# One tile of the RWKV mixing solved in two 64-row blocks, attended products with the values as weights, and GpSimd's block copies before its split

**Profiler page.** How to read it: one execution, slowest core, us unless ns; L and a number is a source line. 1 busy time by engine, 2 the same in 40 slices (tenths; PEclk the granted TensorE clock), 3 DMA queues, 4 the chain that set the end, 5 groups by cost and what they waited for, 6 DMA issues and landing times.

```text
span 1907.8 us, 31570 instructions
## 1 busy us (share of the span) xinstructions
PE 1806.3 (95%) x12559; PEld 1718.8 (90%) x12559; DVE 1032.6 (54%) x1282; ACT 469.0 (25%) x813; POOL 515.4 (27%) x318
## 2 busy tenths in 40 slices
PE   6999999999999938999979899999999999999998
PEld 5999999888989936888779899999999999999998
DVE  5977513777568835877769665444454444400000
ACT  4222233443322103454511222212112121100000
POOL 3222222221223402112112232223322332343322
PEclk8999999999999978999989899999999999999999
DMA  4121231343675583385453342333333232473221
GB/s 177 67 88 68 88 90 35 122 155 138 206 205 172 170 250 80 100 211 138 152 189 122 108 166 103 120 110 111 111 132 111 88 103 70 177 282 100 79 88 48
DMA packets 172495, 244.72 MB, mean 128 GB/s; under 512 B 60112, under 2 KB 129408, under 8 KB 171392
## 3 DMA queue, kind: packets, MB, share of 16 engines
q1 hardware_dynamic: 124744, 150.90, 25.3%
q10 hardware_dynamic: 47656, 92.46, 14.1%
HBM read 173.26 MB, written 88.87 MB: 137 GB/s over the span
## 4 chain that ended last, share of the span: by engine, by line
PE 85%; DVE 8%; DMA 3%; issue 2%; SPq 2%; ACT 1%; POOL 0%; ACTq 0%; DVEq 0%; POOLq 0%
PE bank L2056 51%; PE bank L2606 13%; PE bank L2140 4%; PE bank L2162 2%; PE bank L2524 2%; PE bank L2328 2%; DMA skc<-in_skc 1%; PE bank L2307 1%; PE bank L2076 1%; PE bank L2416 1%; PE bank L2422 1%; DVE nsum L1378 1%; PE bank L2316 1%; PE bank L2273 1%; PE bank L2208 1%
## 5 line engine op out<-in xcount | busy, mean ns | idle before, releaser
L2056 PE MATMUL bank<-ahi,whi 128*128 128x344 f32 x1776 | 574.3, 323 | 0.8 <-ACT vst L889 0.6
L2056 PE MATMUL bank<-ahi,wlo 128*128 128x344 f32 x1776 | 567.5, 320 | 0.0
L2056 PE MATMUL bank<-alo,whi 128*128 128x344 f32 x1776 | 566.9, 319 | 0.0
L735 POOL TENSOR_SCALAR whi<-wraw 128x1024 fp32r<-128x1024 f32 x130 | 151.7, 1167 | 1162.6 <-PE bank L2056 814.6
L2056 PEld LDWEIGHTS bank<-ahi,whi 128*128 128x128 f32 x1776 | 333.7, 188 | 10.9 <-issue 8.4
L2056 PEld LDWEIGHTS bank<-alo,whi 128*128 128x128 f32 x1776 | 333.7, 188 | 1.5 <-issue 1.4
L2056 PEld LDWEIGHTS bank<-ahi,wlo 128*128 128x128 f32 x1776 | 333.7, 188 | 0.0
L737 POOL TENSOR_TENSOR wlo<-wraw,whi 128x1024 fp32r<-128x1024 f32 x130 | 319.7, 2459 | 10.9
L1982 DVE TENSOR_TENSOR ug<-bank,nrs 128x344 f32<-128x344 f32 x132 | 67.9, 515 | 231.1 <-PE bank L2056 230.1
L2606 PE MATMUL bank<-hhi,whi 128*128 128x344 f32 x528 | 168.2, 320 | 1.7 <-DVE yst L2039 1.1
L2606 PE MATMUL bank<-hhi,wlo 128*128 128x344 f32 x528 | 168.0, 319 | 0.0
(11 more groups left out here) (329 smaller groups left out, 2952.5 us busy)
## 6 DMA issues: line engine op xcount, KB each, us to landing
wraw<-in_wst SPq DMA_DIRECT2D x136, 512.0 KB, 3.5
hloT<-hlo_st ACTq DMA_DIRECT2D x22, 516.0 KB, 2.8
hlo<-hloT ACTq DMA_DIRECT2D x22, 516.0 KB, 10.4
gT<-stage ACTq DMA_DIRECT2D x16, 516.0 KB, 3.6
nq<-nqs SPq DMA_DIRECT2D x16, 512.0 KB, 3.4
nq<-nq SPq DMA_DIRECT2D x16, 512.0 KB, 4.5
out_qkT<-stage ACTq DMA_DIRECT2D x12, 516.0 KB, 3.0
gring<-gT ACTq DMA_DIRECT2D x12, 516.0 KB, 4.2
```

Source lines behind the costliest of these rows:

```text
L735: nc.gpsimd.tensor_scalar(whi[:, s], wraw[:, s], 1.0, 0.0, ALU.mult, ALU.add).then_inc(sem("w_hi"), 1)
L2056: last = pe.matmul(out[:, 0:PC], wpart[a][:, s, k], by[b][:, k, n * PC:(n + 1) * PC], start=(k == 0 and (a, b) == (0, 0)), stop=(k == KD - ...
```

**Timings so far.**

| what | us |
|---|---|
| device time, median of 3 | 1905.37 |
| device time of the profiled execution | 1909.9 |
| its span | 1907.8 |
| before the mixing loop, 0 to 680.3: TensorE busy, granted clock | 652.55, 0.99 |
| tile 0, 680.3 to 745.7: TensorE busy, granted clock | 25.23, 0.69 |
| tiles 1 to 7, 745.7 to 950.4: TensorE busy, granted clock | 201.34, 1.00 |
| the rest, 950.4 to 1907.8: TensorE busy, granted clock | 927.15, 0.99 |
| tile 0: GpSimd's copy into `ti` starts / into `tt` ends | 721.36 / 723.5 |
| tile 1: GpSimd's copy into `ti` starts, released by the DMA into `tb` | 731.87 |

**Reference program.**

```python
def step(S, inp):                      # RWKV-7, per token and head, 64 x 64 state
    r_t, w_t, k_t, v_t, na_t, nb_t = inp
    sa = jnp.einsum('bhij,bhj->bhi', S, na_t)
    S = S * w_t[:, :, None, :] + sa[..., None] * nb_t[:, :, None, :] + v_t[..., None] * k_t[:, :, None, :]
    return S, jnp.einsum('bhij,bhj->bhi', S, r_t)
...
    o = jnp.einsum('bqhj,bqjhd->bqhd', jnp.exp(scores - lse[..., None]), vg)   # attention, 64-wide heads
```

**Change tried.** The join to the 128 x 128 inverse goes, and with it `ti` and its copy. Two 64-row blocks of u are solved in turn instead: the first with the upper 64 x 64 inverse, then a product of N's lower left block with it is added to the bank of g, then the second with the lower inverse. The attended products take the values as weights, which gives the output with channels on partitions; ScalarE copies it into `ot` and two transposes per unit bring it back (`token_major`). The first half of `nq` is held twice (`nq0`), the order of the parts within a tile changes, and GpSimd copies the blocks of tiles 0, 1 and 2 ahead of the two splits. Cut to its core:

```diff
             def load_inverse(i):
                 if i:
-                    sp.wait_ge(sem("mm_x"), i)
-                    sp.wait_ge(sem("mm_join"), 3 * i)
-                    sp.wait_ge(sem("t_copied"), 2 * i)
+                    sp.wait_ge(sem("mm_join"), 2 * i)
+                    sp.wait_ge(sem("t_copied"), i)
                 for a in range(2):
                     for q in range(P // BL):
                         rows_ = slice(BL * q, BL * (q + 1))
                         sp.dma_start(tb[a][rows_, :, rows_], tb_d[a, :, q, i].rearrange("h j k -> j h k"))                            .then_inc(sem("tb_loaded"), 16)
-                sp.dma_start(nq[0][:], nq_d[i, :, :, 0]).then_inc(sem("nq0_loaded"), 16)
+                sp.dma_start(nq0[i % 2][:], nq_d[i, :, :, 0]).then_inc(sem("nq0_loaded"), 16)
             def load_last_products(i):
                 if i:
...
                         dst = dst[:, s].rearrange("p c (r i) -> p c r i", r=2)
                     nc.gpsimd.tensor_copy(dst, src).then_inc(sem("qz_ready"), 1)
+            def diagonal_blocks(i):
+                pool.wait_ge(sem("tb_loaded"), 16 * 8 * (i + 1))
+                if i:
+                    pool.wait_ge(sem("pe_tile"), step("mm_u2", i - 1))
+                else:
+                    pool.wait_ge(sem("u_dve"), U_DVE.index("z_out") + 1)
+                nc.gpsimd.tensor_copy(tt[:], tb[1][:]).then_inc(sem("t_copied"), 1)
+            for i in range(3):
+                diagonal_blocks(i)
+                pool.wait_ge(sem("t_copied"), i + 1)
             for s in range(2):
                 pool.wait_ge(sem("mm_piece"), 3 * B_RO - 3 + 3 * s)
                 split(B_RO // 2, s)
             pool.wait_ge(sem("w_split"), B_RO + 2)
-            def diagonal_blocks(i):
-                pool.wait_ge(sem("tb_loaded"), 16 * 8 * (i + 1))
-                if i:
-                    pool.wait_ge(sem("mm_x"), i)
-                else:
-                    pool.wait_ge(sem("u_dve"), U_DVE.index("z_out") + 1)
-                nc.gpsimd.tensor_copy(ti[:], tb[0][:]).then_inc(sem("t_copied"), 1)
-                if i:
-                    pool.wait_ge(sem("pe_tile"), step("mm_u", i - 1))
-                pool.wait_ge(sem("t_copied"), 2 * i + 1)
-                nc.gpsimd.tensor_copy(tt[:], tb[1][:]).then_inc(sem("t_copied"), 1)
-            for i in range(3):
-                diagonal_blocks(i)
-                pool.wait_ge(sem("t_copied"), 2 * i + 2)
             for u in range(8, 8 * G):
                 if u % 3 == 0 and u // 3 > 2 and u // 3 < NT:
                     pool.wait_ge(sem("qz_ready"), 2 * (u - 8))
                     diagonal_blocks(u // 3)
-                    pool.wait_ge(sem("t_copied"), 2 * (u // 3) + 2)
+                    pool.wait_ge(sem("t_copied"), u // 3 + 1)
                 side_by_side(u)
             pool.wait_ge(sem("qz_ready"), 16 * (G - 1))
...
                 nc.scalar.activation(pt[:, s, 1], bank[0][:].rearrange("p (h t) -> p h t", h=H), ACT.Copy)\
                     .then_inc(sem("a_pt_cur"), 1)
+            def attended(g, i, s):
+                u = 8 * g + 2 * i + s
+                act.wait_ge(sem("mm_att"), u + 1)
+                nc.scalar.activation(ot[:], bank[3 if u < 8 * G - 1 else 0][:, 0:2 * P].rearrange("p (c t) -> p c t", c=2), ACT.Copy)\
+                    .then_inc(sem("o_copied"), 1)
             def store(g, i, s):
                 u = 8 * g + 2 * i + s
...
                 attend(turned_weights, i, 0)
                 if before:
                     deviation(i - 1)
+                attend(attended, i, 0)
                 attend(weighed, i, 1)
                 attend(store, i, 0)
                 turned(i, 2)
-                act.wait_ge(sem("pe_tile"), step("mm_gv", i))
-                nc.scalar.activation(gv[:], bank[2][:], ACT.Copy).then_inc(sem("act_tile"), 1)
+                act.wait_ge(sem("pe_tile"), step("mm_w1", i))
+                nc.scalar.activation(gv[upper], bank[2][upper], ACT.Copy).then_inc(sem("act_tile"), 1)
                 attend(turned_weights, i, 1)
-                act.wait_ge(sem("pe_tile"), step("mm_u", i))
-                nc.scalar.activation(uu[:], bank[4][:], ACT.Copy).then_inc(sem("act_tile"), 1)
+                act.wait_ge(sem("pe_tile"), step("mm_u1", i))
+                nc.scalar.activation(uu[upper], bank[4][upper], ACT.Copy).then_inc(sem("act_tile"), 1)
+                act.wait_ge(sem("pe_tile"), step("mm_w2", i))
+                nc.scalar.activation(gv[lower], bank[2][lower], ACT.Copy).then_inc(sem("act_tile"), 1)
                 if i == NT - 1:
                     act.wait_ge(sem("or_loaded"), 32)
                     for n in range(2):
...
             def crossed_blocks(i):
-                dve.wait_ge(sem("mm_join"), 3 * i + 1)
+                dve.wait_ge(sem("mm_join"), 2 * i + 1)
                 for first, second in pairs_of:
                     src = bank[4][second, 0:RH * BL].rearrange("p (h x) -> p h x", h=RH)
...
             def joined_blocks(i):
-                dve.wait_ge(sem("t_copied"), 2 * i + 1)
-                dve.wait_ge(sem("mm_join"), 3 * i + 2)
-                for first, second in pairs_of:
-                    src = bank[2][second, 0:RH * BL].rearrange("p (h x) -> p h x", h=RH)
-                    nc.vector.tensor_copy(ti[second, :, first], src).then_inc(sem("join_ready"), 1)
-                dve.wait_ge(sem("t_copied"), 2 * i + 2)
-                dve.wait_ge(sem("mm_join"), 3 * i + 3)
+                dve.wait_ge(sem("t_copied"), i + 1)
+                dve.wait_ge(sem("mm_join"), 2 * i + 2)
                 for q, (first, second) in enumerate(pairs_of):
                     src = bank[2][0:BL].rearrange("p (h q x) -> p h q x", h=RH, q=2)[:, :, q]
                     nc.vector.tensor_copy(tt[first, :, second], src).then_inc(sem("join_ready"), 1)
-            def crossed(i):
-                dve.wait_ge(sem("mm_x"), i + 1)
-                nc.vector.tensor_copy(xx[lower, :, upper], bank[2][lower].rearrange("p (h t) -> p h t", h=RH))\
-                    .then_inc(sem("x_ready"), 1)
-            def joined(i):
-                dve.wait_ge(sem("mm_tt"), i + 1)
-                nc.vector.tensor_copy(tt[upper, :, lower], bank[2][upper].rearrange("p (h t) -> p h t", h=RH))\
-                    .then_inc(sem("tt_ready"), 1)
+            def solved(i):
+                dve.wait_ge(sem("pe_tile"), step("mm_u2", i))
+                nc.vector.tensor_copy(uu[lower], bank[4][lower]).then_inc(sem("u2_ready"), 1)
             def scores(g, i, s):
                 u, prev = 8 * g + 2 * i + s, has_previous(g, i, s)
...
             def attended(g, i, s):
                 u = 8 * g + 2 * i + s
-                dve.wait_ge(sem("mm_att"), u + 1)
-                nc.vector.tensor_copy(ob[:, s, 0:256], bank[3 if u < 8 * G - 1 else 0][:, 0:256]).then_inc(sem("a_out"), 1)
+                dve.wait_ge(sem("mm_back"), u + 1)
+                nc.vector.tensor_copy(ob[:, s, 0:256], bank[3 if u < 8 * G - 1 else 0][:, 256:512]).then_inc(sem("a_out"), 1)
...
                 pe.wait_ge(sem("a_pt_prev"), u + 1)
                 for back in (1, 0) if prev else (0,):
                     for h in range(H):
-                        last = pe.matmul(bank[b][:, h * HD:(h + 1) * HD], pt[:, s, 1 - back, h],
-                                         vg[:, 2 * i + s - back, h * HD:(h + 1) * HD],
-                                         start=(h == 0 and back == prev), stop=(h == H - 1 and back == 0),
+                        last = pe.matmul(bank[b][f[h % 2], (h // 2) * P:(h // 2 + 1) * P],
+                                         vg[:, 2 * i + s - back, h * HD:(h + 1) * HD], pt[:, s, 1 - back, h],
+                                         start=(h < 2 and back == prev), stop=(h >= H - 2 and back == 0),
                                          skip_group_check=True)
                 last.then_inc(sem("mm_att"), 1)
+            def token_major(g, i, s):
+                u = 8 * g + 2 * i + s
+                b = 3 if u < 8 * G - 1 else 0
+                pe.wait_ge(sem("o_copied"), u + 1)
+                for c in range(2):
+                    last = pe.transpose(bank[b][:, (2 + c) * P:(3 + c) * P], ot[:, c], C("ident"))
+                last.then_inc(sem("mm_back"), 1)
             def attend(part, i, n):
                 if unit(i, n):
...
                     pe.wait_ge(sem("zeroed"), ZEROED.index("crossed") + 1)
                 for h in range(RH):
                     for first, second in pairs_of:
-                        last = pe.matmul(bank[4][second, h * BL:(h + 1) * BL], nq[0][:, h, second], tb[0][:, h, first],
+                        last = pe.matmul(bank[4][second, h * BL:(h + 1) * BL], nq0[i % 2][:, h, second], tb[0][:, h, first],
                                          start=True, stop=True)
                 last.then_inc(sem("mm_join"), 1)
...
                 pe.wait_ge(sem("turned"), 3 * i + 1)
```

(93 more changed lines are left out.)

**Forecast.** TensorE was taken to bound the mixing loop in tiles 1 to 7, but not tile 0. 22 us from tile 1's earlier start plus 14 us over the loop gave 36 us, hence 1869 us, range 1856 to 1884.

**After the run.** Faster: a run takes 0.52% less time than it did.

The change brings the median from 1905.37 us (1901.11 to 1905.56, 5 runs) to 1894.49 us (1892.97 to 1897.6, 5 runs): ratio 0.9948, 95% interval 0.9933 to 0.9963. It is faster by about 11 us (0.5%), where 36 were forecast. The profiled span went from 1907.8 to 1892.4 us; the profiled execution of the kernel before was 4.5 us above its median.

A forecast was written before the change was run, and what follows sets the result against it.

The forecast's parts named there:

- The wait of tile 0 goes, and tile 1 starts some 25 us earlier: Tile 0: TensorE's 37.20 us wait for joined blocks goes; tile 1 starts at about 720 instead of 745.68 us.
- For the clock 3 us were given back: Tile 1: 3 us taken off the gain, as TensorE's products after a long idle took 1.96 instead of 1.07 us.
- The prices of the products: Each tile: substitution saves 1.4 us; attended products, less transposes, save 0.6 us for 11 units, 0.2 for 13.
- 20 us over the loop: Mixing loop: TensorE work saved, 11 us by the substitution and 9 us by the attended products.
- less 6 us for waits: Mixing loop: 6 us taken off because the new chain of four copies sits among other ScalarE work.
- 14 us won over the loop: Mixing loop: net gain of the cheaper products, 20 us saved with 6 us taken off for waits.
- the sum: Whole kernel: 22 us from the earlier start of tile 1 plus 14 us over the loop, 36 us.
- The strongest way to the other side: Loop: new copies leave TensorE idle 9 us a tile, eating everything, ending near 1912 us; slower was given 0.03.
- the 22 and 20 us won: 22 us from tile 1 starting 25 us earlier, less 3 for the clock; 20 us from cheaper products over the loop.

The follow-up runs named there:

- the copies alone: The kernel before, with only GpSimd's block copies of tiles 0, 1 and 2 put ahead of its two splits; 1888.04 us, ratio 0.9924.
- the copies and splits alone: The kernel before, with only GpSimd's order changed: copies of tile 0, the two splits, copies of tiles 1 and 2; 1882.52 us, ratio 0.9889.

**Why the prediction was wrong.**

The main cause: only the earlier block copies shorten the kernel. The work that the cheaper products of u and of the attention save does leave TensorE, and turns into waits. With GpSimd's order alone changed, and its two splits (of weight blocks into a high and a low part) put behind the first copy, the kernel took 1882.52 us (ratio 0.9889, 0.9860 to 0.9918); with the cheaper products and their order of the parts added to that it took 1884.04 us (0.9908, 0.9886 to 0.9930). The whole change took 1894.49 us, because it also put the splits at a bad place.

- **The wait of tile 0 goes, and tile 1 starts some 25 us earlier: right, and a little low.** TensorE's wait of 37.20 us became one of 11.57 us before tile 1; tile 0 took 37.2 us instead of 65.3, 28.1 less. The loads of tile 1's blocks, issued from 705.8 us on behind the other loads and there at 714.8 us, set the new wait, as forecast (some 10 us from an issue at about 710). For the clock 3 us were given back; tile 1 took 0.9 us more than before, at a granted clock of 0.93.
- **The prices of the products: right.** Eight attended products took 1.02 instead of 1.93 us, two transposes 0.22 to 0.38 (about 0.3 was said), each of the three new half products 1.07 to 1.14. In tiles 3 to 5 TensorE's busy time fell from about 28.9 to about 26.3 us.
- **"20 us over the loop", less 6 us for waits: this is the step that failed.** TensorE had been busy almost without a gap in these tiles, so its work was taken for the length of a tile. But the hand-overs of the other engines stood just behind it. In the six last tiles of the whole change TensorE's idle time rose from 3.5 to 24.4 us; the forecast counted on 14 us won over the loop, and these tiles lost 10.8. Of these 10.8 us 7.9 go with the place of the splits: with the splits behind the first copy the six tiles took 177.3 us instead of 185.2, still 2.9 more than before, and TensorE's idle time in them was 19.6 us. Some 2 us a tile (1.2 to 2.3) are a new wait before the second half of the key products, 15.2 us in all eight tiles. There the new order lets VectorE mask the first half only behind the copies of the small join and of the attended output. With these key products put back to their later place this wait was gone but for 0.4 us although the removed products were still missing, so the order opens it; but other waits of some 15 us, most of them of the scores for the copies of the weights, came in its place, and the kernel took 1898.41 us. Putting the attended products back did not change the time either: 1886.59 us against 1884.04.
- **The splits were not in the sum.** The forecast asked what the copies gain by standing ahead of the splits and not what the splits do later. They went from a stretch in which TensorE had nothing to do into the end of tile 1, beside VectorE's operations on two SBUF tiles: one took 2.84 us instead of 0.69, another 2.71. TensorE waited 6.10 us, tile 2 took 37.8 us instead of 31.4. With the splits right behind the first copy tile 2 took 31.3 us and the kernel 1884.04 us, against 1894.49 for the whole change. The Trainium skill, GPSIMD Engine Reference, section Specifications, says that GpSimd shares its SBUF interfaces with VectorE and contends with instructions that have two SBUF inputs; the 2.84 against 0.69 us agrees.
- **The end of the loop was not in the sum.** The stretch behind it took 38.4 us instead of 33.9, with one wait of 3.67 us of TensorE and a granted clock of 0.84 instead of 0.94. With the splits moved it was 36.6 us, and without the cheaper products and their order 34.1, so these lengthen it; which of them does was not isolated.
- **The strongest way to the other side**, the new copies leaving TensorE idle 9 us a tile and the kernel near 1912 us, was right that the saving can be eaten by idle time, and wrong in place and size. TensorE waited for the new copies 3.7 us in the whole loop (2.8 for the second block of u, 0.9 for the outputs to be turned back); the masks and the late weights cost more. Idle time in tiles 3 to 5 is 2.1 to 3.7 us, about the work that was saved. Its sum does not come out either: 9 us in each of eight tiles, against the 22 and 20 us won, would end near 1935 us, and 1912 needs some 6 us a tile.

What stays open: whether the substitution in the old order of the parts would bring something, and what the substitution and the attended products each do to the end of the loop. Taken together the two intervals allow the cheaper products, with their order, a gain of some 3 us or a loss of some 10; the 14 us of the forecast are outside.

**What to carry to other kernels.**

A stage in which one engine shows no gap is not proof that its work sets the length: the next chain may stand right behind it, and what is saved then turns into waits, as 13.2 us did here. Before work is taken off the full engine, follow the chain through the others once with that work at zero, and see how far the tile could shrink. And when a piece of work is moved out of the way, ask what runs beside it in its new place; a stall that hides it is a good place to leave it.

**What the runs showed of the hardware that was not expected.**

A VectorE product of two SBUF tiles (128 x 512, f32) took up to 2.84 us beside GpSimd's subtraction of two SBUF tiles, four times the 0.69 us that it takes alone; another, mostly beside GpSimd's scaling of one tile, took 1.34 us. The sizes have a pattern: each of the three operations ended 0.53 to 0.55 us after the GpSimd instruction that was under way when it started (at 747.01, 748.46 and 751.21 us, after ends at 746.47, 747.93 and 750.66). In the run with the copies alone three such operations ended 0.55 us after GpSimd's. They look as if each had waited for that instruction to end; no run tests this.

The granted clock fell after short waits as well, but not after all of them. In the kernel after it was 0.53 in the 5 us that hold the end of the 6.10 us wait (the lower level, 1.2 GHz, for nearly all of them), and sixteen records of scores then took 2.08 us instead of 1.16. Waits of 2.1 us left it at 1.00 in tiles 3 and 5, while tiles 6 and 7 with waits of the same size had 0.94. Nor did like waits cost the same: behind the waits before tile 1, of 11.57 us in the whole change, 11.05 with the splits moved, 11.84 with the copies and splits alone and 15.60 with the copies alone, the granted clock of that tile was 0.93, 0.93, 0.84 and 0.95.
